# Four more up units a layer computed with seven products for eight, three down units in turns, and activation sums made over four units

## The chip, the cores and the metric

The kernel runs on one core of a Trainium2 chip. Its engines are TensorE (PE: matmuls, with the loading of its weights, PEld), VectorE (DVE), ScalarE (ACT), GpSimd (POOL) and SyncE (SP, which here issues the DMAs). The metric is the device time of one execution in microseconds. A profile of one execution gives the span, from the first to the last instruction, and each instruction with its engine, start, duration and what ended the idle time before it. TensorE's clock is granted at 2.4 GHz (1.0) or 1.2 GHz (0.5).

## What is computed

Two layers of a diffusion backbone over 128 context and 512 latent tokens, 640 in all. The change touches the second half of each layer, the gated feed-forward stage:

```python
D_MODEL = 1024; D_FF = 2816; DEPTH = 2          # 22 tiles of 128 in D_FF
...
def conv_ffn(h, p):
    u = h @ p['w_up']
    t = u.shape[1]
    pad = CONV_WIDTH // 2
    up = jnp.pad(u, ((0, 0), (pad, pad), (0, 0)))
    w = p['conv_w']
    u = up[:, 0:t] * w[0] + up[:, 1:t + 1] * w[1] + up[:, 2:t + 2] * w[2] + p['conv_b']
    a, gt = u[..., :D_FF], u[..., D_FF:]
    return (a * jax.nn.silu(gt)) @ p['w_down']
...
    h = rms_norm(x, p['norm_ffn']) * (1.0 + scale_f) + shift_f
    x = x + gate_f * conv_ffn(h, p)
```

## The kernel before

**Data.** Features lie on partitions, the 640 tokens along the free axis. Every fp32 operand of a matmul is split into a high half (rounded to fp32r) and a low half (the rest); a product is three matmuls, high with high, high with low, low with high. A matmul has 128 x 128 weights and moves 320 columns, half the tokens.

**Units.** The stage goes through the 22 tiles of D_FF in three parts (`FPARTS`: 8, 8 and 6 tiles). A part has an up unit for each of its tiles and then 8 down units. An up unit makes two rows, G (gate) and A (value), from 8 k-tiles: 2 rows x 8 k-tiles x 3 x 2 halves = 96 matmuls, in four blocks of 24 (`fprod`, L1868). A down unit has two blocks; block 0 takes the first half of the part's tiles, block 1 the second half with the last tile.

**Seven products.** An up unit is a 2 x 2 by 2 x 2 block product (two rows, two halves of the k-tiles, two halves of the tokens). Units named in `SEVEN` use a scheme of seven products (`wprod`, L1892; 7 x 4 k-tiles x 3 = 84 matmuls) for eight. They need sums of weight blocks (`wsum`, L2966, four a unit, on POOL), sums of activations (`tmake`, L2840, DVE, four a layer), the high and low halves of these (`tsplit`, L2356 on ACT and L2845 on DVE; 1,280 columns each), and five adds a unit that mix products in PSUM (`wmix`, L2857, DVE) after a copy (`wp6`, ACT). Here `SEVEN` names units 4 to 6 of part 0, 0 to 6 of part 1, 0 to 4 of part 2: 15 of 22.

**The ring.** Blocks of weights pass through a ring of four places (`RING`). `fsplit` makes the high half (L2347, ACT) and the low half (L2829, DVE) of a block; the place is free again when the product that used it is done, so a block is split at most four products ahead. Raw weights land in two slots of 8 KB a partition (`funit`: L1523 for up, L1527 for down); the load of unit k + 2 waits until the last raw block of unit k is split.

**After a unit.** For each row `up_conv` (L2367 and L2373 on ACT, two operations L2868 on DVE, called a conv pair here) does the convolution out of PSUM; then `up_silu` (L2385, ACT), `up_prod` (L2877, DVE), `up_fin` (L2391, ACT: the high half of the activation tile, ahi) and `up_low` (L2881, DVE: the low half, alo). An ordinary unit has its row G after two of its four blocks, so conv G runs inside the unit. `down_out` (L2782, DVE) adds a down unit's result to x.

**The order.** `ffn_products` writes out one list of steps, and every engine walks this list in order and runs its own steps, each with waits on semaphores; a wait for a count takes in every step of that kind that stands earlier in the list. Ahead of each block-1 product of the first down units stand other products: the first two down units of a part go in turns (0 block 0, 1 block 0, 0 block 1, 1 block 1), with PSUM pair 3 for unit 1. `tmake` 0 to 3 stand behind the four products of unit 1 of part 0, `tsplit` 0 to 3 behind those of unit 2; DVE's half of `tsplit` waits for ACT's.

Of the kernel before, what the change touches and what calls it, by code (L numbers as in the profile page):

```python
# [39 lines left out]
P = 128  # L40
# [17 lines left out]
SEVEN = [(4, 5, 6), (0, 1, 2, 3, 4, 5, 6), (0, 1, 2, 3, 4)]  # L58
SUB = 1024
BLOCK = SUB // 2  # L60
RING = 4
# [44 lines left out]
def build_plan():  # L106
# [556 lines left out]
    def ffn_blocks():  # L663

        units = []
        for part, (f0, nf) in enumerate(FPARTS):
            for a in range(nf):
                seven = a in SEVEN[part]
                blocks = PRODUCTS if seven else [("raw", i, (G, A)[i // 2], None, "h", None, i % 2 == 0, i % 2 == 1) for i in range(4)]
                units.append(dict(kind="up", seven=seven, part=part, f0=f0, nf=nf, a=a, s=a % 2, blocks=blocks))  # L670
            for a in range(KD):
                blocks = [("raw", i, A, None, "a", None, i == 0, i == 1) for i in range(2)]
                units.append(dict(kind="down", seven=False, part=part, f0=f0, nf=nf, a=a, s=a % 2, pair=3 if a == 1 else a % 2 * 2, blocks=blocks))
        odd = count["unit"] % 2
        for k, u in enumerate(units):
            u.update(k=k, slot=(k + odd) % 2)
        return units

    def ffn_products(l, before):
# [29 lines left out]
        def split():  # L709
# [5 lines left out]
            add("fsplit", raw=src == "raw", slot=u["slot"], off=j * w, j=j, width=w, ring=(q + ring_at) % RING,  # L715
# [91 lines left out]
        for turn in turns:  # L807
# [160 lines left out]
def signals(s):  # L968
# [79 lines left out]
    if k == "tsplit":  # L1048
        return dict(t_hi=1, t_lo=1)
# [160 lines left out]
def program(nc, x_ctx, x_lat, c_lat, cache_dk, cache_dv, cache_ckv, cache_kpe, cache_gk, cache_gv, c_ctx,  # L1210
# [5 lines left out]
    with ctx:  # L1216
# [179 lines left out]
        def _(sp):  # L1396
# [8 lines left out]
            if True:  # L1405
# [106 lines left out]
                def load_ffn(s):  # L1512
# [898 lines left out]
        def _(dve):  # L2411
# [7 lines left out]
            if True:  # L2419
# [422 lines left out]
                def tsplit(s):  # L2842
                    dve.wait_ge(S["t_hi"], n("t_hi", 1))
# [44 lines left out]
                do = dict(y_last=y_last, fsplit=fsplit, tmake=tmake, tsplit=tsplit, wmix=wmix, up_conv=up_conv, up_prod=up_prod, up_low=up_low, gains=gains_, ada_row=ada_row, tail_mod=tail_mod, next_mod=next_mod, mod=modulation, mod_pair=mod_pair, keep=keep, norm=norm, diag=diagonal, xn=xn, apply=apply, split=split, tick=tick, flush=flush, score=score,  # L2888
# [128 lines left out]
```

## Time and profile before

| | us |
|---|---|
| median of 3 runs | 2459.04 |
| lowest, highest | 2458.66, 2459.55 |
| the profiled execution, its own time | 2459.84 |
| its span | 2458.0 |
| granted TensorE clock, mean | 0.996 |

| engine | busy us | share | instructions |
|---|---|---|---|
| PE | 2392.2 | 97% | 16583 |
| DVE | 1566.5 | 64% | 2728 |
| ACT | 1119.1 | 46% | 2148 |
| POOL | 427.5 | 17% | 390 |

The feed-forward stage lies from about 793 to 1237 us in the first layer and from 2005 to 2449 in the second. Busy shares are means over stages; what bounds a stretch is read from the waits and the queues there. In a timeline a row is an instruction or a run of alike ones, with start, duration, engine, line, what it writes and reads, and in brackets the idle time before it and what ended that.

### The profile page before, as it was taken

The numbers are of one execution on the slowest core, as the hardware profiler recorded it, in microseconds if no ns is written. First come the engines' busy times: TensorE is split into PE (matmuls) and PEld (weight loads), VectorE is DVE, ScalarE is ACT, GpSimd is POOL, SyncE is SP. The second block draws the span as 40 slices with busy tenths as digits, with TensorE's granted clock in tenths as the row PEclk, the third lists the DMA queues.
The fourth block names the chain that finished last, engine by engine and source line by source line (L and its number), as shares of the span: only waits on it lengthen the run. The fifth ranks groups of instructions, "written<-read, shape, count | busy, mean of one in ns | idle before, by whom it ended". The sixth has DMA issues, their size and how long they took to land.

```text
span 2458.0 us, 42085 instructions
## 1 busy us (share of the span) xinstructions
PE 2392.2 (97%) x16583; PEld 2173.6 (88%) x16583; DVE 1566.5 (64%) x2728; ACT 1119.1 (46%) x2148; POOL 427.5 (17%) x390
## 2 busy tenths in 40 slices
PE   8999999999999999999999999999999999999999
PEld 6878977798799999999977799778977999999999
DVE  4675366736765875947657743775476559569494
ACT  5454255424533653635444533553245246446263
POOL 0500022033010112304004001220320102032130
PEclk9999999999999999999999999999999999999999
DMA  8212232322033122332322022331210422232322
GB/s 272 82 35 69 76 109 93 123 89 61 19 91 116 52 81 75 87 87 73 116 96 77 18 78 67 98 103 61 82 52 18 138 62 69 78 86 69 87 77 87
DMA packets 254660, 203.31 MB, mean 83 GB/s; under 512 B 10384, under 2 KB 237698, under 8 KB 254466
## 3 DMA queue, kind: packets, MB, share of 16 engines
q1 hardware_dynamic: 247362, 197.68, 26.6%
q10 hardware_dynamic: 7104, 2.95, 0.4%
q8 instruction: 134, 2.20, 0.4%
q14 instruction: 60, 0.49, 0.1%
HBM read 196.51 MB, written 4.10 MB: 82 GB/s over the span
## 4 chain that ended last, share of the span: by engine, by line
PE 92%; DVE 3%; ACT 3%; issue 1%; SPq 0%; DMA 0%; POOL 0%; ACTq 0%; POOLq 0%; DVEq 0%
PE ps L1868 19%; PE ps L1754 16%; PE ps L1892 15%; PE ps L1776 8%; PE ps L1979 6%; PE ps L1993 4%; PE ps L1739 3%; PE ps L1741 3%; PE ps L1740 3%; PE ps L2027 3%; PE ps L1918 1%; PE ps L1611 1%; PE ps L1825 1%; ACT prob L2281 1%; PE ps L2017 1%
## 5 line engine op out<-in xcount | busy, mean ns | idle before, releaser
L2829 DVE TENSOR_TENSOR wlo<-raw,whi 128x512 fp32r<-128x512 f32 (+1 forms) x234 | 181.3, 779 | 175.1 <-ACT whi L2347 175.1
L2576 DVE TENSOR_TENSOR wlo<-raw,whi 128x1024 fp32r<-128x1024 f32 (+2 forms) x136 | 169.0, 1243 | 174.6 <-ACT whi L2148 173.7
L2347 ACT ACTIVATE whi<-raw 128x512 fp32r<-128x512 f32 (+1 forms) x234 | 142.9, 612 | 268.2 <-PE ps L1868 209.6
L2148 ACT ACTIVATE whi<-raw 128x1024 fp32r<-128x1024 f32 (+2 forms) x136 | 139.2, 1023 | 169.1 <-PE ps L1754 105.2
L2932 POOL TENSOR_TENSOR rstd<-smean,mhalf 128x4 f32<-128x4 f32 (+3 forms) x96 | 114.0, 1191 | 519.1 <-DVE smean L2637 518.3
L2665 DVE TENSOR_REDUCE negmax<-ps 128x1 f32<-128x640 f32 x192 | 151.0, 820 | 61.8 <-PE ps L1979 60.7
L2966 POOL TENSOR_TENSOR wsum<-raw 128x512 f32<-128x512 f32 x60 | 80.4, 1341 | 581.7 <-DMA raw<-in_w_up 458.3
L2281 ACT ACTIVATE prob<-ps,negmax 128x640 f32<-128x640 f32 x192 | 150.3, 790 | 68.2 <-DVE negmax L2665 68.2
L1776 PE MATMUL ps<-hhi,whi 128*128 128x320 f32 x512 | 176.3, 344 | 1.5 <-issue 1.5
L1868 PE MATMUL ps<-ahi,whi 128*128 128x320 f32 x698 | 159.2, 309 | 0.0
L1868 PE MATMUL ps<-ahi,wlo 128*128 128x320 f32 x698 | 159.1, 309 | 0.0
L1868 PE MATMUL ps<-alo,whi 128*128 128x320 f32 x698 | 158.9, 309 | 0.0
L1776 PE MATMUL ps<-hhi,wlo 128*128 128x320 f32 x512 | 158.2, 309 | 0.0
L1776 PE MATMUL ps<-hlo,whi 128*128 128x320 f32 x512 | 158.1, 309 | 0.0
L2291 ACT ACTIVATE probT<-ps 128x512 f32<-128x512 f32 (+1 forms) x172 | 88.1, 512 | 153.1 <-PE ps L1993 153.1
L1739 PE MATMUL ps<-whi,hhi 128*128 128x512 f32 (+2 forms) x400 | 146.3, 366 | 1.1 <-ACT vC L2185 0.9
L1741 PE MATMUL ps<-whi,hlo 128*128 128x512 f32 (+2 forms) x400 | 144.5, 361 | 0.0
L1740 PE MATMUL ps<-wlo,hhi 128*128 128x512 f32 (+2 forms) x400 | 144.1, 360 | 0.0
L1993 PEld LDWEIGHTS ps<-ident,prob 128*128 128x128 f32 x840 | 91.2, 140 | 54.6 <-issue 31.6
L1993 PE MATMUL ps<-ident,prob 128*128 128x128 f32 x840 | 127.7, 282 | 8.6 <-DVE prob L2686 2.4
L2347 ACT ACTIVATE whi<-wsum 128x512 fp32r<-128x512 f32 x120 | 75.4, 628 | 100.9 <-PE ps L1892 58.5
L1754 PE MATMUL ps<-hhi,whi 128*128 128x320 f32 x512 | 117.1, 310 | 1.4 <-DVE scale L2461 1.4
(324 smaller groups left out, 6594.6 us busy)
## 6 DMA issues: line engine op xcount, KB each, us to landing
raw<-in_w_up SPq DMA_DIRECT2D x88, 512.0 KB, 5.0
raw<-in_w_in SPq DMA_DIRECT2D x40, 1024.0 KB, 5.3
raw<-in_w_ada SPq DMA_DIRECT2D x29, 1024.0 KB, 5.2
raw<-in_w_down SPq DMA_DIRECT2D x32, 512.0 KB, 3.9
adaw<-in_w_ada SPq DMA_DIRECT2D x8, 1024.0 KB, 11.9
raw<-in_w_o SPq DMA_DIRECT2D x8, 1024.0 KB, 5.1
raw<-in_w_down SPq DMA_DIRECT2D x16, 384.0 KB, 3.4
raw<-in_w_branch_a SPq DMA_DIRECT2D x4, 1024.0 KB, 6.3
```

The lines of the kernel that those rows point to most:

```text
L1739: pe.matmul(out, hhi[:, kt, c], wh, start=kt == 0, stop=False)
L1740: pe.matmul(out, hhi[:, kt, c], wl, start=False, stop=False)
L1741: mm = pe.matmul(out, hlo[:, kt, c], wh, start=False, stop=kt == KD - 1)
L1754: mm = pe.matmul(out, w[:, sub, c], m[:, kt, o:o + HALF], start=first and i == 0 and a == 0, stop=last and i == len(ks) - 1 and a == 2)
L1776: mm = pe.matmul(bank(6)[:, OFF:], w[:, s["sub"], c], m[:, kt, o:o + HALF], start=kt == a == 0, stop=kt == KD - 1 and a == 2)
L1868: mm = pe.matmul(out, w[:, c], m[:, k, o:o + HALF], start=s["first"] and i == 0 and a == 0, stop=s["last"] and k == ks[-1] and a == 2)
L1892: mm = pe.matmul(out, w[:, c], m[:, k, :], start=s["first"] and k == 0 and a == 0, stop=k == 3 and a == 2, skip_group_check=True)
L1993: mm = pe.transpose(bank(bk)[:, i * P:(i + 1) * P], src, ident[:, :])
L2281: act.activation(prob[:, slot + m, :], run(m), ACT.Exp, bias=negmax[:, at], accum_out=sums)\
L2347: act.activation(ring_of(whi, s["ring"], s["width"]), block_source(s), ACT.Copy).then_inc(S["hi_ready"], 1)
L2576: dve.tensor_tensor(dst(wlo), src, dst(whi).bitcast(F32), ALU.subtract).then_inc(S["lo_ready"], 1)
L2829: dve.tensor_tensor(ring_of(wlo, s["ring"], w), block_source(s), ring_of(whi, s["ring"], w).bitcast(F32), ALU.subtract)\
```

## The change

- `SEVEN` names units 3 to 7 of part 0, 0 to 7 of part 1 and 0 to 5 of part 2: 19 of 22. Units 0, 1 and 2 of part 0 stay ordinary. The last unit of each part is now one with seven products.
- The first three down units of a part go in turns: blocks 0 of units 0, 1, 2, then their blocks 1. Unit 1 uses PSUM pair 1, unit 2 pair 3. The weights of down unit 2 go into the upper half of the slot of down unit 0 and are loaded right behind those.
- The activation sums are spread by a table, `T_AT`: `tmake` 0 ahead of unit 1, 1 to 3 behind its products 0 to 2; DVE's half is a step of its own, `tlow`, behind products 0 to 2 of unit 2 and, the last, behind product 1 of unit 3. ACT's `tsplit` 0 stands behind the last product of unit 1, 1 to 3 behind products 0 to 2 of unit 2.
- `up_low` of a part's last unit stands one product later.

```diff
-SEVEN = [(4, 5, 6), (0, 1, 2, 3, 4, 5, 6), (0, 1, 2, 3, 4)]
+SEVEN = [(3, 4, 5, 6, 7), (0, 1, 2, 3, 4, 5, 6, 7), (0, 1, 2, 3, 4, 5)]
...
+T_AT = {(1, 0): [("tmake", 1)], (1, 1): [("tmake", 2)], (1, 2): [("tmake", 3)], (1, 3): [("tsplit", 0)], (2, 0): [("tlow", 0), ("tsplit", 1)],
+        (2, 1): [("tlow", 1), ("tsplit", 2)], (2, 2): [("tlow", 2), ("tsplit", 3)], (3, 1): [("tlow", 3)]}
...
-                units.append(dict(kind="down", seven=False, part=part, f0=f0, nf=nf, a=a, s=a % 2, pair=3 if a == 1 else a % 2 * 2, blocks=blocks))
+                units.append(dict(kind="down", seven=False, part=part, f0=f0, nf=nf, a=a, s=a % 2, pair={1: 1, 2: 3}.get(a, a % 2 * 2), upper=int(a == 2), blocks=blocks))
...
-            if u["kind"] == "down" and u["a"] == 1:
-                d = units[u["k"] - 1]
-                turns[-1] = [(d, 0), (u, 0), (d, 1), (u, 1)]
+            if u["kind"] == "down" and u["a"] < 3:
+                if u["a"] == 2:
+                    turns.append([(d, i) for i in range(2) for d in units[u["k"] - 2:u["k"] + 1]])
...
-            add("funit", src=u["kind"], slot=u["slot"], of=l, f0=u["f0"], nf=u["nf"], a=u["a"], lo_back=back("lo_ready", after),
-                sum_back=back("wsum_ready", sum_at[k - 2, 1]) if older is not None and older["seven"] else None)
+            for u in units[k:k + 3:2] if units[k]["kind"] == "down" and units[k]["a"] == 0 else units[k:k + 1]:
+                if u["k"] == k and u.get("upper"):
+                    return
+                add("funit", src=u["kind"], slot=u["slot"], of=l, f0=u["f0"], nf=u["nf"], a=u["a"], at=u.get("upper", 0) * SUB, lo_back=back("lo_ready", after),
+                    sum_back=back("wsum_ready", sum_at[k - 2, 1]) if older is not None and older["seven"] else None)
...
+        t_step("tmake", 0)
         old = u0
...
-                if any(SEVEN) and u["kind"] == "up" and u["part"] == 0 and u["a"] in (1, 2):
-                    add("tmake" if u["a"] == 1 else "tsplit", i=i)
+                if u["kind"] == "up" and u["part"] == 0:
+                    for kind in T_AT.get((u["a"], i), ()):
+                        t_step(*kind)
...
                             fin(old)
-                            low(old)
...
-                if u is not turn[-1][0] and i == 2:
-                    read_out(u)
-                    plan.append(down_out(u)[1])
+                if u["kind"] == "down" and old["kind"] == "up" and i == 1:
+                    low(old)
+                if u["kind"] == "down" and 3 <= i < 5:
+                    read_out(turn[i][0])
+                    plan.append(down_out(turn[i][0])[1])
...
-                def tsplit(s):
-                    dve.wait_ge(S["t_hi"], n("t_hi", 1))
+                def tlow(s):
+                    dve.wait_ge(S["t_hi"], n("t_hi", -s["hi_back"]))
```

DVE's queue in part 0 of the first layer, before, from its block split behind product 1 of unit 2 into unit 3. vg and va are conv pairs, va<-va,ps is up_prod, alo<-va,ahi is up_low, wlo<-.. a block split, t..l the low halves of the sums:

```order
759 L2829 TENSOR_TENSOR wlo<-raw,whi 128x512
760 L2845 TENSOR_TENSOR t12l<-hfb,t12h 128x1280
761 L2868 SCALAR_TENSOR_TENSOR vg<-ps,PT,vg 128x639 x2
762 L2829 TENSOR_TENSOR wlo<-raw,whi 128x512
763 L2845 TENSOR_TENSOR t34l<-hfa,t34h 128x1280
764 L2829 TENSOR_TENSOR wlo<-raw,whi 128x512
765 L2845 TENSOR_TENSOR t34l<-hfb,t34h 128x1280
766 L2881 TENSOR_TENSOR alo<-va,ahi 128x640
767 L2868 SCALAR_TENSOR_TENSOR va<-ps,PT,va 128x639 x2
768 L2829 TENSOR_TENSOR wlo<-wsum,whi 128x512
```

The same stretch of the changed kernel (L2847 is the block split, L2863 tlow, L2886 a conv pair, L2875 a wmix):

```order
759 L2847 TENSOR_TENSOR wlo<-raw,whi 128x512
760 L2863 TENSOR_TENSOR t12l<-hfb,t12h 128x1280
761 L2886 SCALAR_TENSOR_TENSOR vg<-ps,PT,vg 128x639 x2
762 L2847 TENSOR_TENSOR wlo<-wsum,whi 128x512
763 L2863 TENSOR_TENSOR t34l<-hfa,t34h 128x1280
764 L2847 TENSOR_TENSOR wlo<-wsum,whi 128x512
765 L2899 TENSOR_TENSOR alo<-va,ahi 128x640
766 L2886 SCALAR_TENSOR_TENSOR va<-ps,PT,va 128x639 x2
767 L2847 TENSOR_TENSOR wlo<-raw,whi 128x512
768 L2875 TENSOR_TENSOR wu<-wu,ps 128x320
769 L2847 TENSOR_TENSOR wlo<-wsum,whi 128x512
770 L2863 TENSOR_TENSOR t34l<-hfb,t34h 128x1280
```

The last of the low halves moved from the place behind unit 2's last block split to one behind the mixing add of unit 3's product 1; unit 3's blocks come from wsum.

At the end of part 0, DVE's queue of the changed kernel, from the last mixing add of the last up unit into the down units:

```order
843 L2875 TENSOR_TENSOR ps<-wu,ps 128x320
844 L2847 TENSOR_TENSOR wlo<-raw,whi 128x512
845 L2886 SCALAR_TENSOR_TENSOR vg<-ps,PT,vg 128x639 x2
846 L2886 SCALAR_TENSOR_TENSOR va<-ps,PT,va 128x639 x2
847 L2847 TENSOR_TENSOR wlo<-raw,whi 128x512
848 L2895 TENSOR_TENSOR va<-va,vg 128x640
849 L2847 TENSOR_TENSOR wlo<-raw,whi 128x512
850 L2899 TENSOR_TENSOR alo<-va,ahi 128x640
851 L2847 TENSOR_TENSOR wlo<-raw,whi 128x512 x2
852 L2800 SCALAR_TENSOR_TENSOR xT<-ps,mod,xT 128x128
```

Both conv pairs now stand behind the unit's last product, and up_low (row 850) behind one more block split than before, where row 831 stood right behind up_prod:

```order
829 L2829 TENSOR_TENSOR wlo<-raw,whi 128x512
830 L2877 TENSOR_TENSOR va<-va,vg 128x640
831 L2881 TENSOR_TENSOR alo<-va,ahi 128x640
832 L2829 TENSOR_TENSOR wlo<-raw,whi 128x512 x2
833 L2782 SCALAR_TENSOR_TENSOR xT<-ps,mod,xT 128x128
```

## Rows read from the trace of the kernel before

**Rows 1.** The page: busy us of each engine (share of the span) xinstructions.

```profile
PE 2392.2 (97%) x16583; PEld 2173.6 (88%) x16583; DVE 1566.5 (64%) x2728; ACT 1119.1 (46%) x2148; POOL 427.5 (17%) x390
```

**Rows 2.** Who waited for whom (line, total, times, longest), PE, 2020 to 2450 us.

```profile
PE ps L1892 <- DVE wu L2857: 0.8, 1, 0.8
```

**Rows 3.** Windows, PE: stretch, length, busy (matmuls), clock, DMA share, GB/s.

```profile
810.55:852.79 42.24, 42.24 (x290) 1.00 0.27 75
852.79:890.06 37.27, 37.27 (x254) 1.00 0.26 72
...
960.46:1048.00 87.54, 87.54 (x590) 1.00 0.28 79
1118.40:1180.79 62.39, 62.39 (x423) 1.00 0.27 75
...
2172.05:2260.55 88.50, 87.68 (x591) 1.00 0.28 78
...
1194.87:1237.10 42.23, 42.23 (x290) 1.00 0.55 175
```

**Rows 4.** DVE, 811 to 846 us: timeline, and one window.

```profile
813.71 1.80 DVE L2868 SCALAR_TENSOR_TENSOR vg<-ps,PT,vg 128x639 f32<-128x639 f32 x2 [0.69 <-ACT vg L2373]
...
817.74 0.69 DVE L2829 TENSOR_TENSOR wlo<-raw,whi 128x512 fp32r<-128x512 f32 x1 [0.52 <-ACT whi L2347]
818.35 1.48 DVE L2840 TENSOR_TENSOR hfa<-hfa 128x1280 f32<-128x1280 f32 x1
819.76 0.81 DVE L2877 TENSOR_TENSOR va<-va,ps 128x640 f32<-128x640 f32 x1
...
834.53 2.58 DVE L2845 TENSOR_TENSOR t12l<-hfb,t12h 128x1280 fp32r<-128x1280 f32 x1
837.03 1.79 DVE L2868 SCALAR_TENSOR_TENSOR vg<-ps,PT,vg 128x639 f32<-128x639 f32 x2
838.74 1.33 DVE L2829 TENSOR_TENSOR wlo<-raw,whi 128x512 fp32r<-128x512 f32 x1
839.99 1.48 DVE L2845 TENSOR_TENSOR t34l<-hfa,t34h 128x1280 fp32r<-128x1280 f32 x1
...
843.39 0.82 DVE L2881 TENSOR_TENSOR alo<-va,ahi 128x640 fp32r<-128x640 f32 x1
...
813.00:845.90 32.90, 31.48 (x34) 1.00 0.31 87
```

**Rows 5.** ACT, timeline, 824 to 832 us.

```profile
825.59 0.62 ACT L2347 ACTIVATE whi<-raw 128x512 fp32r<-128x512 f32 x1
826.11 0.87 ACT L2367 ACTIVATE va<-ps,PT 128x640 f32<-128x640 f32 x1
827.08 0.59 ACT L2373 ACTIVATE va<-ps,va,taps_neg 128x1 f32<-128x1 f32 x2
...
828.95 1.26 ACT L2356 ACTIVATE t12h<-hfa 128x1280 fp32r<-128x1280 f32 x1
```

**Rows 6.** Timeline: load issues on SP's queue, weight sums on POOL, 813 to 841 us.

```profile
826.96 0.99 SPq L1523 DMA_DIRECT2D raw<-in_w_up  x2
...
832.76 1.30 POOL L2966 TENSOR_TENSOR wsum<-raw 128x512 f32<-128x512 f32 x1 [43.80 <-DMA raw<-in_w_up]
...
835.72 2.55 POOL L2966 TENSOR_TENSOR wsum<-raw 128x512 f32<-128x512 f32 x1
```

**Rows 7.** Windows, PE, around two falls of the granted clock.

```profile
792.00:795.43 3.43, 2.98 (x24) 1.00 0.00 0
795.43:798.84 3.41, 3.16 (x12) 0.50 0.00 0
...
1246.00:1252.80 6.80, 5.60 (x13) 0.50 0.50 157
```

**Rows 8.** DVE behind a seven product unit, timeline; and the page's down load.

```profile
2224.43 1.80 DVE L2868 SCALAR_TENSOR_TENSOR vg<-ps,PT,vg 128x639 f32<-128x639 f32 x2 [0.39 <-ACT vg L2373]
...
raw<-in_w_down SPq DMA_DIRECT2D x32, 512.0 KB, 3.9
```

More of the change, by code:

```diff
@@ L699, in load @@
                 return
-            u = units[k]
             older = units[k - 2] if k > 1 else None
-            add("funit", src=u["kind"], slot=u["slot"], of=l, f0=u["f0"], nf=u["nf"], a=u["a"], lo_back=back("lo_ready", after),
-                sum_back=back("wsum_ready", sum_at[k - 2, 1]) if older is not None and older["seven"] else None)
+            for u in units[k:k + 3:2] if units[k]["kind"] == "down" and units[k]["a"] == 0 else units[k:k + 1]:
[3 more added lines that the diff above has]
+                    sum_back=back("wsum_ready", sum_at[k - 2, 1]) if older is not None and older["seven"] else None)
         def sums(u, part):
@@ L714, in split @@
             w = BLOCK if u["kind"] == "up" else u["nf"] // 2 * P
-            add("fsplit", raw=src == "raw", slot=u["slot"], off=j * w, j=j, width=w, ring=(q + ring_at) % RING,
+            add("fsplit", raw=src == "raw", slot=u["slot"], off=u.get("upper", 0) * SUB + j * w, j=j, width=w, ring=(q + ring_at) % RING,
                 sum_back=back("wsum_ready", sum_at[u["k"], j // 2] - 1 + j % 2) if src == "sum" else None,
@@ L800, in ffn_products, with t_step @@
             split()
+        t_hi_at = {}
+        def t_step(kind, i):
+            if kind == "tlow":
+                add(kind, i=i, hi_back=back("t_hi", t_hi_at[i]))
+            else:
+                add(kind, i=i)
+                t_hi_at[i] = tally("t_hi")
+        t_step("tmake", 0)
         old = u0
@@ L1048, in signals @@
     if k == "tsplit":
-        return dict(t_hi=1, t_lo=1)
+        return dict(t_hi=1)
+    if k == "tlow":
+        return dict(t_lo=1)
     if k == "cache":
@@ L1526, in load_ffn @@
                         c = s["a"] * P
-                        sp.dma_start(r[:, 0:nf * P].rearrange("p (k c) -> p k c", k=nf),
+                        sp.dma_start(r[:, s["at"]:s["at"] + nf * P].rearrange("p (k c) -> p k c", k=nf),
                                      at(w_down)[:, f0 * P:(f0 + nf) * P, c:c + P]
@@ L2886, in y_last @@
                         dve.tensor_copy(xin[:, t, 7 * P:8 * P], bank(Y_BANKS[t])[:, 3 * P:4 * P]).then_inc(S["y_copied2"], 1)
-                do = dict(y_last=y_last, fsplit=fsplit, tmake=tmake, tsplit=tsplit, wmix=wmix, up_conv=up_conv, up_prod=up_prod, up_low=up_low, gains=gains_, ada_row=ada_row, tail_mod=tail_mod, next_mod=next_mod, mod=modulation, mod_pair=mod_pair, keep=keep, norm=norm, diag=diagonal, xn=xn, apply=apply, split=split, tick=tick, flush=flush, score=score,
+                do = dict(y_last=y_last, fsplit=fsplit, tmake=tmake, tlow=tlow, wmix=wmix, up_conv=up_conv, up_prod=up_prod, up_low=up_low, gains=gains_, ada_row=ada_row, tail_mod=tail_mod, next_mod=next_mod, mod=modulation, mod_pair=mod_pair, keep=keep, norm=norm, diag=diagonal, xn=xn, apply=apply, split=split, tick=tick, flush=flush, score=score,
                           soft=soft, turnp=turnp, values=values, ostat=ostat, osplit=osplit, merge=merge,
```

## The prediction, made before the changed kernel had run

> **Where it stands.** First the page's busy times: TensorE (PE) is busy for 97% of the span [rows 1]. Everything that the change touches lies in the feed-forward stage, so I read who waited for whom there. In the second layer's stage PE is kept waiting by another engine once, for 0.8 us [rows 2]. PE bounds the stage; the change takes products from PE, and the question is whether VectorE (DVE) still delivers in time.
>
> **What it takes away.** Windows cut at unit borders give the price of a unit [rows 3]: three ordinary up units take 42.24 us, 14.08 each. Seven units with seven products take 87.54 in the first layer, 88.50 in the second; three take 37.27, five 62.39. All 22 of these give (87.54 + 88.50 + 37.27 + 62.39) / 22 = 12.53 us each. The change turns 4 ordinary units a layer into such units, 8 in all: 8 x (14.08 - 12.53) = **12.4 us less**. By matmuls alone (84 for 96, at 42.24 / 288 = 0.147 us) it would be 8 x 12 x 0.147 = 14.1; the difference is that products wait a little for the mixing adds (wmix), which a unit keeps.
>
> **What it moves: the activation sums.** Unit 3 of part 0 now has seven products. Its first, third, fourth and seventh need the four sums and their low halves. PE's clock in the trace: products of unit 1 begin at 810.55, a quarter unit is 3.52 us, so unit 3 begins at 810.55 + 28.16 = 838.7 (before, unit 4 began the sevens at 852.79 [rows 3]). The first product waits for tlow 0 to 2, the third for tlow 3, since its wait counts all four.
>
> Can DVE be there? From 813.0 to 845.9 it is busy 31.48 of 32.90 us [rows 4]. In that queue the third tlow (t34l<-hfa) starts at 839.99 and lasts 1.48, so it ends at 841.5 [rows 4]. The order's first two fences, and the code ahead of them, show that ahead of this step stands the same work as before: seven block splits, four tmake, two tlow, five conv pairs, two up_prod, one up_low. So it can only come earlier by idle time that is removed. tmake 0 fills the gap of 0.69 before 813.71, and the 0.52 before 817.74 goes: 1.2 us, 840.3. But a new gap appears. ScalarE (ACT) now has tsplit 0 (1.26) ahead of its part of conv A of unit 1 (0.87, then 0.59 for the edges, 0.10 between) [rows 5], and tsplit 0 waits for all four tmake. Walking the queue with start-to-start times (block split 0.60, tmake or tlow 1.41, conv pair 1.71, up_prod 0.73, up_low 0.74 [rows 4]) and the sums' POOL time below, tmake 3 ends near 828.7, ACT's part of conv A near 831.5, DVE had reached it at 830.1: 1.4 us idle. The third tlow ends near 841.7. **First wait: 841.7 - 838.7 = 3.0 us a layer.**
>
> Then PE does two products (3.5 us) and stands at the third at 845.2. DVE has yet to do, in this order: block split 0.60, up_low 0.74, conv A 1.71, block split 0.60, wmix 1 (0.40: 320 columns where up_prod's 640 take 0.73), block split 0.60, tlow 3 (1.48): 6.1 us, so 847.8 at best. Even with no backlog tlow 3 stands behind the split of the block whose ring place the second product frees: ACT's half 0.63, DVE's 0.60, tlow 1.48 make 2.7 us after that product. That is the floor of the second wait.
>
> **POOL's sums beside it.** A weight sum and a DVE operation with both operands in SBUF do not run together: the second tlow lasts 2.58 us for 1.48 where it overlaps [rows 4], from 834.53 to 837.11, and the next POOL sum (issued at 835.72, when the one before ended) lasts 2.55 for 1.30 and so begins when that tlow is over [rows 6]. This cost DVE 1.10 there and 0.64 on a block split (1.33 for 0.69). Unit 3's load is issued at 813.05; the load of 826.96 lets POOL start at 832.76 [rows 6], 5.8 us later, so unit 3's sums now run from 818.9 on, among the tmake: a block split, a tmake and a block split are each held, 0.4, 1.2 and 0.7, which is the 2.3 us in the walk above. Unit 4's first sums start when the third sum-block split is done, about 840.4, and meet a block split and an up_low: one POOL sum (1.30) in front of each, 2.6 us less the ends, 2.5. Tlow 3 then ends at 847.8 + 2.5 = 850.3. **Second wait: 850.3 - 845.2 = 5.1 us a layer**, between 2.7 (floor) and 6.
>
> Here the Trainium skill bears on the row: SBUF — State Buffer, section Who interferes with whom, says that a DVE instruction with two SBUF inputs contends with a GpSimd instruction that reads SBUF, and that the second to issue fully blocks. The trace agrees for tlow. No up_low of the trace overlaps a sum, so for that one it is a reading from tlow's row; without it the second wait would be 3.8.
>
> **Clock.** The granted clock fell to 0.50 (1.2 GHz) at 795.43 for 3.41 us and at 1246.0 for 6.80 us; ahead of the first PE was busy 2.98 of 3.43 us [rows 7]. PE idle for 5 us in one piece is less work than that. A stretch at 0.50 costs half of itself if PE has work: 1.7 or 3.4 us. Zero to 6.8 in both layers; I take one fall of 3.41, **1.7 us**, since most of a fall may lie inside the wait.
>
> **What it adds at the part ends.** The last unit of a part has seven products now: both its rows are ready only after the last. In a run of sevens, a unit that ended near 2222.0 gave conv pairs from 2224.43, two of 1.8 us [rows 8]. For the last tile follow conv G, conv A, up_prod, ACT's copy (0.7: 640 columns where a block split's 512 take 0.62 [rows 5]), up_low. Down unit 1's load is issued some 4 us before the unit ends and lands 3.9 us later [rows 8]; ACT and DVE hold for it, which puts conv G at about +4.1 after the last product. Then: conv pairs to +7.6, block split and up_prod +8.9, copy +9.6, a block split (it waits for down unit 1) +10.9, up_low +11.7. PE needs the tile after three down blocks and three of four tiles of the fourth; a block of 24 matmuls is 3.52 us, so +13.2. Four of six part ends are covered by 1.5 us. In the parts of six tiles a block is 42.23 / 16 = 2.64 [rows 3], so the tile is wanted at +9.7, and the chain with shorter splits and loads ends at +10.2 to +10.6. So 0.5 to 0.9, two times: **1.2 us**, between 0 and 4. Down unit 2's load moves up on SP to stand behind unit 0's, a whole unit early; only unit 1's is tight, as it needs the slot of the last up unit. If the third down unit were not in turn, the tile would be wanted 3.5 us (2.6) sooner, and this would cost some 2 to 3.5 us at each of the six.
>
> Added DVE and ACT work (three more splits and five wmix a unit) costs nothing by itself where a run of sevens flows: before, DVE did it at 12.53 us a unit. In an 8 unit run it may slip once more as at the 88.50 row, 1.0.
>
> **Sum**, in the profiled execution: span 2458.0 - 12.4 + 2 x 3.0 + 2 x 5.1 + 1.7 + 1.2 = 2464.7, and 1.8 around it gives 2466.5. Its own time of 2459.84 is 0.8 over the median of the three runs (2459.04). Forecast **2465.7 us**.
>
> **Rivals.** A measurement of this kernel can tell about 0.2%, 4.9 us, from no change: below 2454.1 is faster, above 2464.0 slower.
> (a) Shorter waits: POOL's sums fall beside conv pairs, which read PSUM and are not held, and the clock stays. Then 3.0 + 2.7 a layer: 2459.0 - 12.4 + 11.4 + 1.2 = **2459.2**. For it: up_prod and wmix read PSUM too, and the conv pair of 837.03 keeps its 1.79 beside a sum [rows 4, 6]. Against: the queue is full, so something that is held is nearly always next.
> (b) On the other side: DVE is not late for the first product. It decides at 838.7: if the third tlow is done by then, only the 2.7 stays, 2459.0 - 12.4 + 5.4 = **2452.0**; without even that, 2446.6. For it: tmake 0 starts in time that was idle, and the new gap of 1.4 and the 2.3 of POOL are walked, not seen. Against: both would have to go together, 841.7 - 1.4 - 2.3 = 838.0.
> (c) More than walked: the clock at 0.50 for 6.8 us in each layer, the part ends at their upper bound: 2465.7 + 5.1 + 2.8 = **2473.6**.
> (d) The change does not do what it says, the seven product units run slower in longer runs: each part loses one slip of 1.0, 6 us on top of (a): **2465.2**.
>
> **Chances.** Forecast 0.42, (a) 0.29, (b) 0.15, (c) 0.09, (d) 0.05. The forecast's own range is 2462 to 2470; with (a) and most of (c) it is 2453 to 2473. Faster 0.15; same 0.32 ((a) and the low end of the forecast); slower 0.53.
>
> **What would show it.** In the trace after: PE's waits for DVE's t34l operations, one at the first product of unit 3 (3.0 us) and one at the third (5.1), the same in both layers; an ordinary unit 14.08 and a seven 12.5; the third tlow near 841.7 in the first layer, with DVE idle about 1.4 before conv A of unit 1; POOL's first sum near 819. At the end of six-tile parts PE waits for alo for under 1 us, elsewhere not at all. A granted clock of 0.50 after about 850 would confirm the clock's term. The forecast is wrong if the two waits come to less than 7.2 us a layer (-12.4 + 2 x 7.2 + 1.7 + 1.2 = 4.9, the edge of no change), or if the sevens' units leave 12.5.

## The result, and the profile after

| | before | after |
|---|---|---|
| median, us | 2459.47 | **2467.28** |
| lowest, highest | 2458.37, 2459.73 | 2465.74, 2469.07 |
| runs | 7 | 7 |
| span of the profiled execution | 2458.0 | 2466.3 |
| granted TensorE clock, mean | 0.996 | 0.995 |

The ratio is 1.0033, with a 95% interval from 1.0023 to 1.0043: the changed kernel is slower by 0.33%, and the interval leaves no room for no change. The forecast was 2465.7 us with a range of 2453 to 2473, and slower was its likeliest side.

The page's busy line of the changed kernel, which answers to [rows 1]:

```profile
PE 2385.5 (97%) x16487; PEld 2160.9 (88%) x16487; DVE 1605.8 (65%) x2792; ACT 1133.6 (46%) x2180; POOL 480.0 (19%) x422
```

PE has 96 matmuls fewer and is busy for 6.7 us less, yet the span is 8.3 us longer, so 15.0 us of idle time are new on PE. Work at a slower clock counts as busy and is not in these 15.0. The view of who waited for whom (line, total, times, longest), PE over the whole span of the changed kernel, the lines of the feed-forward stage:

```profile
PE ps L1910 <- DVE t34l L2863: 11.6, 4, 3.1
...
PE ps L1910 <- DVE wu L2875: 2.5, 4, 0.7
...
PE ps L1886 <- DVE alo L2899: 1.5, 2, 0.8
```

Before, this stage had one such line of 0.8 us in the second layer [rows 2]. Now four waits for low halves of the sums (two a layer) cost 11.6 us, mixing adds 2.5, and the part ends 1.5. Where the first line's waits lie, in PE's timeline of the first layer:

```profile
838.19 0.46 PE L1886 MATMUL ps<-hhi,wlo 128*128 128x320 f32 x2
841.40 0.39 PE L1910 MATMUL ps<-t12h,whi 128*128 128x320 f32 x1 [2.75 <-DVE t34l L2863]
...
846.38 0.31 PE L1910 MATMUL ps<-hhi,wlo 128*128 128x320 f32 x1
849.69 0.60 PE L1910 MATMUL ps<-t12h,whi 128*128 128x320 f32 x1 [3.00 <-DVE t34l L2863]
```

Unit 2 starts its last two matmuls at 838.19 (0.147 each), so unit 3 was due at 838.48. Its first product starts at 841.40, 2.9 late; its third at 849.69. Between these lie two products of 1.76 us at full clock, so the third is 849.69 - 838.48 - 3.52 = **7.7 us late** in all. In the second layer the same two starts are 2058.39 and 2066.61, with unit 3 due at 2055.47: 2.9 and 7.6 late.

DVE's timeline over the same stretch, which answers to [rows 4] and to the order's fences:

```profile
831.00 1.80 DVE L2886 SCALAR_TENSOR_TENSOR va<-ps,PT,va 128x639 f32<-128x639 f32 x2 [1.47 <-ACT va L2391]
...
839.76 1.48 DVE L2863 TENSOR_TENSOR t34l<-hfa,t34h 128x1280 fp32r<-128x1280 f32 x1
841.20 1.75 DVE L2847 TENSOR_TENSOR wlo<-wsum,whi 128x512 fp32r<-128x512 f32 x1
842.87 1.89 DVE L2899 TENSOR_TENSOR alo<-va,ahi 128x640 fp32r<-128x640 f32 x1
844.68 1.79 DVE L2886 SCALAR_TENSOR_TENSOR va<-ps,PT,va 128x639 f32<-128x639 f32 x2
846.39 0.68 DVE L2847 TENSOR_TENSOR wlo<-raw,whi 128x512 fp32r<-128x512 f32 x1
846.99 0.48 DVE L2875 TENSOR_TENSOR wu<-wu,ps 128x320 f32<-128x320 f32 x1
847.45 0.69 DVE L2847 TENSOR_TENSOR wlo<-wsum,whi 128x512 fp32r<-128x512 f32 x1
848.06 1.48 DVE L2863 TENSOR_TENSOR t34l<-hfb,t34h 128x1280 fp32r<-128x1280 f32 x1
```

Between the third and the last t34l DVE never stands. PE is waiting for a full queue, not for one late operation. The block split and the up_low take 1.75 and 1.89 us for 0.69 and 0.82. Beside them stand POOL's weight sums, in its timeline (answering to [rows 6]):

```profile
818.58 2.19 POOL L2984 TENSOR_TENSOR wsum<-raw 128x512 f32<-128x512 f32 x1 [29.15 <-DMA raw<-in_w_up]
...
839.99 2.41 POOL L2984 TENSOR_TENSOR wsum<-raw 128x512 f32<-128x512 f32 x1 [13.74 <-DVE wlo L2847]
842.47 1.60 POOL L2984 TENSOR_TENSOR wsum<-wsum,raw 128x512 f32<-128x512 f32 x1
```

The sum issued at 839.99 ends at 842.40 and the split beside it at 842.95, as if the sum had first waited for the t34l to end (841.24) and the split then for the sum; the next sum ends at 844.07, and the up_low (842.87 to 844.76) has its 0.82 mostly after that.

PE in windows, as in [rows 3] and [rows 7] (stretch, length, busy, clock, DMA share, GB/s):

```profile
842.76:846.17 3.41, 3.41 (x15) 0.50 0.00 0
846.17:849.59 3.42, 0.52 (x4) 1.00 0.00 0
849.59:853.00 3.41, 3.31 (x12) 0.50 0.02 5
966.71:1067.67 100.96, 100.25 (x674) 1.00 0.28 79
1123.99:1199.68 75.69, 75.11 (x506) 1.00 0.26 72
2181.86:2283.53 101.67, 100.46 (x674) 1.00 0.28 78
```

From unit 1 to the end of the stage the clock is granted at 1.2 GHz twice in the first layer. The fall of 842.76 makes the first two products of unit 3 last 5.1 us for 3.5, but behind them PE waits for the same t34l anyway, so here it costs nothing (DVE never stood for PE either). The fall of 849.59 meets 3.31 us of work and costs half of it, 1.7. In the second layer only the first kind appears (2057.91 to 2061.32). The last three rows are runs of eight, six and eight seven-product units, from the first product to the start of what follows: 12.62, 12.62 and 12.71 us each, where 12.53 was taken.

### The profile page after: what moved, and what is told of

The parts are those of the page before. It is cut to its first block, busy times and chain, and to the rows that moved or that the text cites. A ratio compares the mean times of both kernels' runs of the same rounds, so it can differ in the third digit from the quotient of the medians.

```text
span 2466.3 us, 42171 instructions
## 1 busy us (share of the span) xinstructions
PE 2385.5 (97%) x16487; PEld 2160.9 (88%) x16487; DVE 1605.8 (65%) x2792; ACT 1133.6 (46%) x2180; POOL 480.0 (19%) x422
## 4 chain that ended last, share of the span: by engine, by line
PE 87%; DVE 7%; ACT 4%; issue 2%; POOL 0%; DMA 0%; ACTq 0%; SPq 0%; DVEq 0%; POOLq 0%
PE ps L1910 18%; PE ps L1772 16%; PE ps L1886 12%; PE ps L1794 8%; PE ps L1997 6%; PE ps L2011 4%; PE ps L1757 3%; PE ps L1759 3%; PE ps L1758 3%; PE ps L2045 3%; PE ps L1629 1%; PE ps L1936 1%; ACT prob L2299 1%; PE ps L2035 1%; PE ps L1953 1%
## 5 line engine op out<-in xcount | busy, mean ns | idle before, releaser
L2847 DVE TENSOR_TENSOR wlo<-raw,whi 128x512 fp32r<-128x512 f32 (+1 forms) x226 | 185.1, 820 | 154.4 <-ACT whi L2365 154.1
L2594 DVE TENSOR_TENSOR wlo<-raw,whi 128x1024 fp32r<-128x1024 f32 (+2 forms) x136 | 169.0, 1243 | 174.4 <-ACT whi L2166 173.4
L2365 ACT ACTIVATE whi<-raw 128x512 fp32r<-128x512 f32 (+1 forms) x226 | 136.8, 610 | 234.4 <-PE ps L1886 135.7
L2984 POOL TENSOR_TENSOR wsum<-raw 128x512 f32<-128x512 f32 x76 | 108.3, 1425 | 562.5 <-DMA raw<-in_w_up 419.2
L1794 PE MATMUL ps<-hhi,whi 128*128 128x320 f32 x512 | 176.3, 344 | 1.5 <-issue 1.5
L1794 PE MATMUL ps<-hhi,wlo 128*128 128x320 f32 x512 | 158.2, 309 | 0.0
L1794 PE MATMUL ps<-hlo,whi 128*128 128x320 f32 x512 | 158.1, 309 | 0.0
L2365 ACT ACTIVATE whi<-wsum 128x512 fp32r<-128x512 f32 x152 | 95.5, 628 | 113.4 <-PE ps L1910 78.8
L1910 PE MATMUL ps<-hhi,whi 128*128 128x320 f32 x456 | 143.8, 315 | 2.6 <-DVE wu L2875 2.5
L1910 PE MATMUL ps<-hhi,wlo 128*128 128x320 f32 x456 | 141.3, 310 | 0.0
L1910 PE MATMUL ps<-hlo,whi 128*128 128x320 f32 x456 | 141.3, 310 | 0.0
```

The costliest lines, as they stand in the source:

```text
L1794: mm = pe.matmul(bank(6)[:, OFF:], w[:, s["sub"], c], m[:, kt, o:o + HALF], start=kt == a == 0, stop=kt == KD - 1 and a == 2)
L1910: mm = pe.matmul(out, w[:, c], m[:, k, :], start=s["first"] and k == 0 and a == 0, stop=k == 3 and a == 2, skip_group_check=True)
L2365: act.activation(ring_of(whi, s["ring"], s["width"]), block_source(s), ACT.Copy).then_inc(S["hi_ready"], 1)
L2594: dve.tensor_tensor(dst(wlo), src, dst(whi).bitcast(F32), ALU.subtract).then_inc(S["lo_ready"], 1)
L2847: dve.tensor_tensor(ring_of(wlo, s["ring"], w), block_source(s), ring_of(whi, s["ring"], w).bitcast(F32), ALU.subtract)\
```

## The experiments

Each edit is made to the changed kernel. A median is of several runs, beside runs of the kernel before on the same chip (medians 2458.81, 2459.52 and 2458.18).

| run | median us | ratio to before, 95% interval | span |
|---|---|---|---|
| e1_own_sum | 2456.22 | 0.9992 (0.9983 to 1.0001) | 2453.9 |
| e2_unit3_ordinary | 2453.93 | 0.9979 (0.9969 to 0.9988) | 2452.3 |
| e3_turns_only | 2458.50 | 0.9998 (0.9988 to 1.0007) | 2457.1 |
| e4_two_in_turn | 2484.61 | 1.0104 (1.0089 to 1.0120) | 2480.8 |
| e5_tlow3_early | 2468.02 | 1.0035 (1.0022 to 1.0048) | 2467.4 |
| e6_sums_held | 2466.24 | 1.0031 (1.0019 to 1.0043) | 2462.8 |
| e7_own_sum_low_first | 2455.18 | 0.9986 (0.9977 to 0.9995) | 2453.4 |
| e9_queue_spread | 2456.78 | 0.9988 (0.9979 to 0.9997) | 2453.4 |
| e10_low_first | **2451.42** | 0.9973 (0.9962 to 0.9984) | 2450.1 |
| e11_unit3_again | 2452.54 | 0.9976 (0.9966 to 0.9985) | 2450.8 |

e11 is the kernel of e2 once more. The two medians lie 1.4 us apart, so a difference of that size between medians taken at different times is settled by the trace or not at all.

### e3: everything but the four units

```diff
-SEVEN = [(3, 4, 5, 6, 7), (0, 1, 2, 3, 4, 5, 6, 7), (0, 1, 2, 3, 4, 5)]
+SEVEN = [(4, 5, 6), (0, 1, 2, 3, 4, 5, 6), (0, 1, 2, 3, 4)]
```

> The kernel before with the new turns of three, the new place of down unit 2's weights and the new places of the activation sums, but with the 15 units of before. Theory: all of this lies beside PE's products, tlow 3 is not read before unit 4: 2459.5, within 1. Rival (turns of three or the moved sums cost by themselves): above 2461.

Measured 2458.50, no change that can be told. Three down units in turns, the spread sums and the later up_low do neither good nor harm by themselves; the loss comes with the four units.

### e2: unit 3 alone back to an ordinary one

```diff
-SEVEN = [(3, 4, 5, 6, 7), (0, 1, 2, 3, 4, 5, 6, 7), (0, 1, 2, 3, 4, 5)]
+SEVEN = [(4, 5, 6, 7), (0, 1, 2, 3, 4, 5, 6, 7), (0, 1, 2, 3, 4, 5)]
```

> The changed kernel with unit 3 of part 0 ordinary, 18 units of 22 with seven products. Theory: unit 3 costs 7.7 us of waits a layer and brings 1.55, so leaving it ordinary gives 2467.3 - 2 x (7.7 - 1.55) - 1.6 = 2453.4. Rival (the loss is at the part ends, in the three units that were made sevens there): it gives back little, 2464 or more.

Measured 2453.93, and 2452.54 in e11, so the theory holds and its rival (2464 or more) does not. This one unit a layer costs 13 to 15 us of the two layers (2467.28 less these), though its own products are 2 x 1.55 = 3.1 us cheaper by the prediction's price. The trace of the changed kernel gives 7.7 + 7.6 + 1.7 for the fall of the clock - 3.1 = 13.9. The three units at the part ends do not earn all that they should: six of them at 1.55 are 9.3 us, and against the kernel before on the same chip the medians give 4.9 and, in e11, 5.6 (the spans 5.7 and 7.2). Waits for alo (1.3 us) and for mixing adds (1.2) take part of the rest. In the trace no t34l wait is left; of the stage's lines this stands between 795 and 1250 us:

```profile
PE ps L1886 <- DVE alo L2899: 0.7, 1, 0.7
```

### e1: a product waits for its own sum only

The wait of L1910's products counts all the low halves that stand earlier in the list. Product 3 of a unit uses t12, whose low half is done in the first layer by 837.53, 12 us before the product starts.

```diff
-                add("wprod", half=half, m=m, b=b, **s)
+                add("wprod", half=half, m=m, b=b, t_back=back("t_lo", t_lo_at[b]) if m == "t" else None, **s)
...
-                        pe.wait_ge(S["t_lo"], n("t_lo"))
+                        pe.wait_ge(S["t_lo"], n("t_lo", -s["t_back"]))
```

> The changed kernel, but each product that reads an activation sum waits for the low half of its own sum, not for all that stand earlier in the list (the first product of unit 3 then needs tlow 0 and 1, the third tlow 0, the fourth tlow 2, the seventh tlow 3). Theory (PE waits for low halves that it doesn't yet read, and the clock falls because of it): both waits of unit 3 go, tlow 0 and 1 are done by 837.5, PE is there at 838.5; what stays is under 1 us at the seventh product. 2467.3 - 2 x 7.7 - 1.6 (the fall of the clock at 849.6) = 2450.3, no granted clock of 0.50 after 811 in the first layer's up units. Rival (DVE as a whole is too slow from unit 3 on, so PE would be held at another place, by block splits or wmix): PE waits elsewhere for much the same, 2462 to 2467.

Measured 2456.22, 11.1 us under the changed kernel: both t34l waits are gone. Nor did the clock fall between 800 and 1246 us. But the sum expected 2450.3, and 5.9 are missing (of spans, 12.4 came back for 17.0). Who waited for whom, PE, 800 to 1250 us, then PE's and DVE's timelines there:

```profile
PE ps L1911 <- DVE wu L2876: 2.9, 3, 2.0
...
PE ps L1887 <- DVE alo L2900: 0.7, 1, 0.7
```

```profile
846.00 0.31 PE L1911 MATMUL ps<-t34h,wlo 128*128 128x320 f32 x1
848.28 0.38 PE L1911 MATMUL ps<-hhi,whi 128*128 128x320 f32 x1 [1.97 <-DVE wu L2876]
```

```profile
841.83 1.75 DVE L2848 TENSOR_TENSOR wlo<-wsum,whi 128x512 fp32r<-128x512 f32 x1
843.51 1.92 DVE L2900 TENSOR_TENSOR alo<-va,ahi 128x640 fp32r<-128x640 f32 x1
845.35 1.79 DVE L2887 SCALAR_TENSOR_TENSOR va<-ps,PT,va 128x639 f32<-128x639 f32 x2
847.06 0.68 DVE L2848 TENSOR_TENSOR wlo<-raw,whi 128x512 fp32r<-128x512 f32 x1
847.65 0.48 DVE L2876 TENSOR_TENSOR wu<-wu,ps 128x320 f32<-128x320 f32 x1
```

The fifth product waits for the first mixing add, which stands behind the same full queue as before. It is 2.1 us late (848.28 less 846.15), and the sixth and the seventh add 0.6 each. So the loss at unit 3 was two things. With its delay the unit took 21.6 and 20.0 us in the changed kernel (838.48 to 860.05, 2055.47 to 2075.47), here it takes 15.8 in each layer (839.11 to 854.90, 2048.12 to 2063.92), and 12.5 is the price of such a unit. Of 16.5 us too much, 10.0 came from counting sums that the product doesn't use, with the fall of the clock behind it; 6.5 are DVE's real backlog, which the counted waits had hidden. An ordinary unit takes 14.08, so unit 3 with seven products remains the dearer one by 1.7 a layer.

### e5: the last low half earlier

```diff
-        (2, 1): [("tlow", 1), ("tsplit", 2)], (2, 2): [("tlow", 2), ("tsplit", 3)], (3, 1): [("tlow", 3)]}
+        (2, 1): [("tlow", 1), ("tsplit", 2)], (2, 2): [("tlow", 2), ("tsplit", 3)], (2, 3): [("tlow", 3)]}
```

> The changed kernel with tlow 3 behind the last product of unit 2 instead of behind product 1 of unit 3. Theory (the second wait is tlow 3's place in DVE's queue): it now stands behind one block split, ahead of up_low, conv A, two splits and a mixing add. It ends near 845.5 where PE arrives between 844.9 and 846.4, so the second wait goes and the first stays at 3 us; the steps pushed behind it may hold a later product for 1 to 2 us. 2467.3 - 2 x (4.6 - 1.5) = 2461, and up to 1.6 less where the clock falls once less. Rival (DVE's total work sets the time): 2466 to 2467, the wait only moves to the next mixing add.

Measured 2468.02; my theory missed by 7. The rival was right that the wait only moves, but it does not move to the next mixing add: both waits become one, ahead of the first product (who waited for whom, whole span; then a PE window):

```profile
PE ps L1910 <- DVE t34l L2863: 13.8, 2, 6.9
```

```profile
842.18:852.42 10.24, 5.71 (x21) 0.50 0.00 0
```

I had seen that tlow 3 would be out of unit 3's way and had not seen that, counted, it now stands ahead of product 0. The first product starts 7.1 us late (846.71, due at 839.65), where the two waits had cost 7.7 up to the third. That saves 0.6, and the clock takes more: it falls inside the long wait and stays down over 5.71 us of work, 2.9 us lost in the first layer (in the second 6.83 us with 4.67 of work, from 2060.74).

### e6: POOL's sums held back

The first two weight sums of unit 4 wait for a low half of the activation sums. The expectation says tlow 3, the last; the count in the edit lets POOL go at the third already, ahead of the operations that were to be kept free. So the theory was tested for the block split alone.

```diff
-            add("wsum", slot=u["slot"], part=part, lo_back=back("lo_ready", sums_at[part]) if part in sums_at else None)
+            add("wsum", slot=u["slot"], part=part, t_more=int(u["part"] == 0 and u["a"] == 4 and part == 0), lo_back=back("lo_ready", sums_at[part]) if part in sums_at else None)
...
+                    if s["t_more"]:
+                        pool.wait_ge(S["t_lo"], n("t_lo", 1))
```

> The changed kernel, but POOL's first two weight sums of unit 4 start only after tlow 3. Theory (a POOL sum and a DVE operation with both operands in SBUF exclude each other, 1.1 us each on the block split at 841.2 and the up_low at 842.9): these take 0.69 and 0.82, tlow 3 ends 2.1 us sooner, and the second wait is that much shorter: 2467.3 - 2 x 2.1 = 2463.1. Rival (these operations are long for another reason, such as the fp32r write): durations and time stay, 2467.

2466.24, with an interval that overlaps the changed kernel's; expected was 2463.1. Only half of the hold went (DVE, then POOL):

```profile
842.70 0.69 DVE L2847 TENSOR_TENSOR wlo<-wsum,whi 128x512 fp32r<-128x512 f32 x1
843.31 1.93 DVE L2899 TENSOR_TENSOR alo<-va,ahi 128x640 fp32r<-128x640 f32 x1
```

```profile
842.92 1.63 POOL L2986 TENSOR_TENSOR wsum<-raw 128x512 f32<-128x512 f32 x1 [15.18 <-DVE t34l L2863]
```

The block split has its 0.69 again, but the sum, released by the t34l, is in front of the up_low (1.93) all the same. From the third t34l's end to the last one's start it is 5.72 us (842.74 to 848.46) where the changed kernel has 6.82 (841.24 to 848.06): 1.1 less, and the third product is 6.6 us late for 7.7. In the second layer nothing is gained: the clock fell under the first two products (2056.53 to 2059.95), DVE stood 0.69 us for the second, and the third is 7.7 late again. So one saving of 1.1 is left, as the medians have it (1.0). The run does show that POOL's sum is what lengthens that split. What sums held until the last low half would give was not measured.

### e4: two down units in turns, as before

Of the diff, the turns' part; unit 2's load and up_low go back too.

```diff
-            if u["kind"] == "down" and u["a"] < 3:
-                if u["a"] == 2:
-                    turns.append([(d, i) for i in range(2) for d in units[u["k"] - 2:u["k"] + 1]])
+            if u["kind"] == "down" and u["a"] == 1:
+                d = units[u["k"] - 1]
+                turns[-1] = [(d, 0), (u, 0), (d, 1), (u, 1)]
```

> The changed kernel with two down units in turn as before (unit 1 in pair 3, up_low at its old place). Theory: the cover at each part end is one block shorter, and down unit 1 needs pair 3, which conv G of the last up unit leaves only 5 to 6 us after its last product where it is wanted at 3.5 (2.6): 2.5 us at each of the six ends, less the 1.8 that is lost there now, 2467.3 + 15 - 1.8 = 2480. Rival (the third turn is not needed): 2467, unchanged.

2484.61: the third unit in turns is worth some 17 us here by medians, 14.5 by spans (the profiled execution is the fastest of four). Who waited for whom, PE, 840 to 1250 us:

```profile
PE ps L1909 <- DVE t34l L2862: 7.2, 2, 4.5
PE ps L1885 <- issue: 7.0, 3, 2.3
```

Six part ends of 2.3 us (14.0 over the span) take the place of 1.5, 12.5 more; the spans differ by 14.5, and of the rest part is the clock, which falls three times under work here (850.67, 2072.64, 2297.92) and once in the changed kernel. By the times the waits are for PSUM pair 3, as the expectation said, and not for the last tile's low half. At the end of part 0 PE's second down block and conv G stand as follows (PE, then DVE):

```profile
917.09 0.54 PE L1885 MATMUL ps<-ahi,whi 128*128 128x320 f32 x2 [2.34 <-issue]
```

```profile
915.20 1.79 DVE L2885 SCALAR_TENSOR_TENSOR vg<-ps,PT,vg 128x639 f32<-128x639 f32 x2
```

The profile names nobody for the wait, but conv G ends at 916.99 and PE starts 0.1 later. The same trace settles what the clock does to the waits. Here it stayed at 2.4 GHz over the first two products of unit 3, and the second wait is 4.5 us, not 3.0. The third product (850.32, unit due at 839.18) is 7.6 late, the same as in the changed kernel.

### e7 and e9: own sums, and the queue behind them

e7 is e1 with up_low of a part's last unit back in its old place. e9 is e7 with tlow 3 one product later and up_low of unit 1 moved from unit 2 to unit 3's fourth product, so that less stands ahead of the first mixing add:

```diff
-        (2, 1): [("tlow", 1), ("tsplit", 2)], (2, 2): [("tlow", 2), ("tsplit", 3)], (3, 1): [("tlow", 3)]}
+        (2, 1): [("tlow", 1), ("tsplit", 2)], (2, 2): [("tlow", 2), ("tsplit", 3)], (3, 2): [("tlow", 3)]}
...
-                    if i == (5 if u["seven"] else 3):
+                    if i == (5 if u["seven"] else 3) and not (u["part"] == 0 and u["a"] == 2):
                         low(old)
+                    if u["part"] == 0 and u["a"] == 3 and i == 3:
+                        low(units[1])
```

> The kernel of e1_own_sum with up_low of a part's last unit back at its old place, ahead of the block split that waits for down unit 1. Theory (at the six-tile parts PE waits 0.9 us for the last tile's low half because that split stands ahead of it): up_low ends 1.2 us sooner and both waits go, 1.8 us in all: 2456.2 - 1.8 = 2454.4. Rival (the tile is late because of the conv pairs alone): 2456.2.

> The kernel of e7_own_sum_low_first with DVE's queue thinned ahead of unit 3's mixing adds: tlow 3 behind product 2 of unit 3, up_low of unit 1 behind its product 3. In e1_own_sum PE waited 2.1 us a layer at the fifth product for mixing add 1, which stood behind an up_low held by a POOL sum. Theory (what is left is this queue, POOL's lock in it): mixing add 1 is done near 846.2 where PE arrives at 846.1, the wait goes to under 0.3: 2454.4 - 2 x 2.0 = 2450.4, faster than before by 0.35%. Rival (unit 3 with seven products cannot be served by DVE at this place): the wait moves to the seventh product and 2454 stays.

e7: 2455.18, between its theory (2454.4) and its rival (2456.2). The two waits for alo (1.4 us) are gone, but those for mixing adds rose from 5.8 to 7.8 us over the span, so the span is only 0.5 shorter. e9: 2456.78, no gain where 2450.4 was expected, as its rival said. Who waited for whom, PE, whole span, e9, and DVE's timeline:

```profile
PE ps L1912 <- DVE ps L2877: 4.9, 2, 2.4
```

```profile
847.74 1.67 DVE L2849 TENSOR_TENSOR wlo<-raw,whi 128x512 fp32r<-128x512 f32 x1
849.33 2.58 DVE L2865 TENSOR_TENSOR t34l<-hfb,t34h 128x1280 fp32r<-128x1280 f32 x1
```

The fifth product no longer waits, but the seventh does, by 2.4 us: the low half that was put off now meets POOL's next sums and takes 2.58 for 1.48. In e5 and here the backlog only moved; no order tried removed it.

### e10: unit 3 ordinary and up_low in its old place

e2's unit list with up_low in its old place.

```diff
-SEVEN = [(3, 4, 5, 6, 7), (0, 1, 2, 3, 4, 5, 6, 7), (0, 1, 2, 3, 4, 5)]
+SEVEN = [(4, 5, 6, 7), (0, 1, 2, 3, 4, 5, 6, 7), (0, 1, 2, 3, 4, 5)]
...
                             fin(old)
+                            low(old)
...
-                if u["kind"] == "down" and old["kind"] == "up" and i == 1:
-                    low(old)
```

> Unit 3 of part 0 in six tiles as in e2, and up_low of a part's last unit back in its old place, ahead of the first product group of the down unit (nothing else changed). The part ends with six down tiles wait 0.71 + 0.65 us in e2 (steps of 991 and 928 ns against the ordinary 280); they go, as they went in the run with both own-sum waits and early up_low. If that is all, 2453.9 - 1.4 = 2452.5 us. The rival: the early up_low delays the third block's split for product 3 to 4, whose steps were 1207, 886, 1024 and 1100 in that other run against 747 and 1034 in e2, and what is won at the ends is lost there: 2453.5 to 2454.5.

> The kernel of e2_unit3_ordinary once more, with more rounds, beside e10 on the same chip: 2453.9 us if it repeats, ratio 0.9979 to the kernel before. It is the measure against which e10 is read.

2451.42 beside 2452.54 for e11. In the traces the waits for alo (e11: 1.3 us) are gone, and those for mixing adds are 1.0 for 0.4; the medians' difference of 1.1 fits this, but the intervals overlap. Against the kernel before it is 0.27% faster (0.9973, 0.9962 to 0.9984), with 18 of 22 units, and 0.64% faster than the changed kernel. The medians give 6.8 us, the spans 7.9, of the 6 x 1.55 = 9.3 that six more such units should give.

## Why the prediction was right

**The sum.** Each term beside what the trace of the changed kernel shows, in us:

| term | predicted | measured |
|---|---|---|
| eight units for ordinary ones, at 12.53 | -12.4 | -12.4 |
| unit 3's third product late | 2 x 8.1 | 7.7 + 7.6 |
| of it ahead of the first product | 2 x 3.0 | 2.9 + 2.9 |
| clock, the fall of 849.59 | +1.7 | +1.7 |
| part ends | +1.2 | +2.0 |
| the other 36 seven-product units over 12.53 | 0 | +2.6 |
| the stage from unit 1 on, both layers | +6.7 | +9.2 |
| everything else | 0 | -0.9 |
| span | +6.7 | +8.3 |

The stage from unit 1 on and unit 0 ahead of it, as PE windows, in the changed kernel and then in the kernel before:

```profile
810.32:1242.98 432.66, 424.72 (x2846) 0.99 0.30 86
2027.31:2461.98 434.67, 426.88 (x2883) 1.00 0.27 78
794.30:810.32 16.02, 15.37 (x100) 1.00 0.01 2
```

```profile
810.55:1237.10 426.55, 426.55 (x2894) 1.00 0.30 87
2022.12:2453.67 431.55, 430.73 (x2931) 1.00 0.28 79
793.82:810.55 16.73, 16.28 (x100) 0.90 0.00 1
```

The mechanism was right: unit 3's waits, where they stand and what they wait for. That the total came within 1.6 us is partly luck. The stage grew by 9.2, 2.5 more than forecast, and 1.5 of this was given back at a place that the change does not touch: in the kernel before the clock fell in unit 0 in both layers (795.43 and 2007.16), in the changed kernel's profiled execution in neither, and unit 0 took 16.0 us there for 16.7 and 16.8. (In the measured column two remainders of 0.5 cancel: the 30 old units took 12.51 and not 12.53, and unit 3 behind its third product was that much faster.)

Two terms were too small. The 36 other units take 453.68 us (100.96, 101.67, 75.69, 74.95, and 50.34 and 50.07 for four behind unit 3), 12.60 each. Part of it is waits for mixing adds, 2.5 us for 0.8 before. The rest is the price: in both kernels the first unit of a run takes 12.32 us, the last 12.39 and one between them 12.56 where nothing waits (before: 960.46, 972.78, 985.34; 1035.60, 1048.00), so an added unit costs more than the average of short runs. The prediction named a slip of up to 1.0 and left it out of the sum. The part ends cost 1.0 each by windows (in the first layer 43.30 us, 1199.68 to 1242.98, for 42.23), more than the wait in the row, 0.8.

The prediction's own sign of being wrong was two waits of together under 7.2 us a layer. By the rows they are 5.8 and 5.9, so read by the rows the sign came up; by the starts of the products unit 3 is 7.7 and 7.6 late, and it did not. The rows leave out what the slower clock adds to the two products between the waits. One slip in the rivals: the 2452.0 of (b) leaves out the part ends' 1.2.

**The first wait** was right by its steps: the third low half ended at 841.24 (841.7 said), DVE stood 1.47 us ahead of conv A of unit 1 (1.4 said), POOL's sums began at 818.58 (818.9 said) and held three DVE operations for 2.1 us together (2.3 said).

**The second wait** was right in what PE loses and wrong in its form. The rows read 3.0 and 3.1, not 5.1, since a fall of the clock stretched the two products ahead. In e4's first layer, where the clock held, the same wait is 4.5. By starts it is 4.8 in the changed kernel (849.69 - 841.40 - 3.52); the last low half was done at 849.54, 0.8 earlier than walked, with POOL holding DVE for 2.1 us of it, 2.5 said. Reading 3.1 as "POOL's sums cost less" would have been a mistake. And the wait was never one for data of that product: the prediction said that it counts all four sums and did not draw the conclusion that most of the loss, 10.0 of 16.5 us in both layers, could be had back by counting fewer (e1).

**POOL.** Up_low was held by a sum, 1.89 us for 0.82; until then no row had shown it. The Trainium skill (SBUF — State Buffer, Who interferes with whom) says that a DVE instruction with two SBUF inputs contends with GpSimd's reads; for up_low and the block split this case's traces now agree, with 1.75 for 0.69 on the split and 0.69 again when e6 moved the sum away. Conv pairs, which read PSUM, kept their 1.79: in the changed kernel 93 of their 176 operations overlap a sum, if only in part, and every one takes 0.87 to 0.89 us.

**The part ends.** Up_low ended 10.6 us after the last product of the first six-tile part, within the 10.2 to 10.6 given. The changed kernel's first layer, DVE's timeline and then who waited for whom, PE, 1199 to 1243 us:

```profile
1202.96 1.79 DVE L2886 SCALAR_TENSOR_TENSOR vg<-ps,PT,vg 128x639 f32<-128x639 f32 x2
...
1209.43 0.82 DVE L2899 TENSOR_TENSOR alo<-va,ahi 128x640 fp32r<-128x640 f32 x1
```

```profile
PE ps L1886 <- DVE alo L2899: 0.8, 1, 0.8
```

The waits come to 1.5, within the range of 0 to 4 as the 2.0 by windows is; the eight-tile parts have none. Without the third unit in turns the prediction said 2 to 3.5 at each end, since the tile would be wanted sooner. e4 measured waits of 2.3, but for PSUM pair 3: the number fits, the reason was another one.

**The rivals.** (a) needed POOL's sums to fall beside conv pairs and so a second wait of 2.7; they fell beside a block split and an up_low, and it was 4.8 by starts. (b) fell by the t34l row at 839.76: the third low half was not done by 838.7. (c) did not come: one fall of 3.41 us that cost anything, not 6.8 us in each layer. (d) is there as a small term, units at 12.60, worth 2.6 us where it said 6; it came on top of the forecast's waits and not in their place.

**What stays open.** Why the clock falls in one layer and not in the other at the same waits, and in unit 0 in some traces and not in others. In e6's first layer PE waited 2.75 and 3.4 us with a clock of 1.00 throughout, in its second layer it fell twice. No run was made for it. One fall was worth up to 1.7 us at these waits, so a forecast for a stretch with such waits stays open by as much for each.

## What to carry to other kernels

When an operation is moved closer to its consumers, read the waits as counts: a product that waits for "all so far" waits for the last one in the list, whatever it reads. Before putting one more unit of a cheaper scheme into a stretch, look at how full the helping engine's queue is there; here it was busy for 31.48 of 32.90 us ahead of unit 3, and the unit was paid for in waits, while units 4 to 7 behind it have no wait for a low half (e2). And cost a wait by when the next product starts, not by the idle time in its row, for a slower clock ahead of it hides part of it. Price an added unit by one in the middle of a run, not by the average of short runs.

## What was unexpected of the hardware

- A fall of the granted clock to 1.2 GHz lasted 3.41 us at the two waits of the changed kernel, and where a wait for a full DVE queue followed, it cost nothing (third product 7.7 and 7.6 us late, and 7.6 in e4 without it). Where DVE had caught up it did cost: in e6 the third product is 6.6 late at a clock of 1.00 and 7.7 late in the layer with the fall. Over a single wait of 6.9 us it lasted 10.24 us and ran 5.71 us of work at half speed (e5).
- A DVE operation and a POOL sum in SBUF seem to hand each other the delay in turns: the sum of 839.99 took 2.41 behind a t34l, the split behind that sum 1.75, the next sum 1.60, the up_low behind it 1.89 (sums alone take 1.27 to 1.30). Four operations in a row were long after a single meeting.
